# A two-layer encoder trunk: projections and outputs 512 columns at a time, and an unused matmul per attention tick

## The diff under test

Layer 0's input projection (for both halves) and the outputs of both layers take blocks of 512 columns (a first block of 416) instead of 256, each loaded as two halves of the depth. One matmul covers a block and accumulates over both loads, so there are half as many matmuls of twice the width, and one evacuation reads a whole block. The number of ticks of these parts and their costs in the plan stay the same. Where the attention runs beside the picks (the second half of layer 0, both halves of layer 1), TensorE does one further 128x448 matmul per tick, into columns of the `valued` bank that nothing reads; it stands ahead of the wait for ScalarE's copy of the turned weights. Layer 1's projection is as it was.

```diff
@@ class Ahead
-            for i in range(2):
-                g = 2 * n + i
-                if g >= 2:
-                    pe.wait_ge(self.emptied, g - 1)
-                for k in range(KD):
-                    last = self.nc.tensor.matmul(b.bank[g % 2][:, 0:cols], b.hT_ahead[:, k, i * P:(i + 1) * P],
-                                                 b.ahead_slots[n % 2][:, k, 0:cols], start=(k == 0), stop=(k == KD - 1))
-                    if k == KD - 1:
-                        last.then_inc(self.filled, 1)
-                    if k % AHEAD == AHEAD - 1:
-                        yield
...
+                if n > 0 and not upper:
+                    pe.wait_ge(self.emptied, 2 * n - 1 + i)
+                for j in range(KD // 2):
+                    last = self.nc.tensor.matmul(b.bank[i][:, 0:cols], b.hT_ahead[:, upper * KD // 2 + j, i * P:(i + 1) * P],
+                                                 self.slot(c)[:, j, :], start=(upper == 0 and j == 0),
+                                                 stop=(upper == 1 and j == KD // 2 - 1))
+                    if j == KD // 2 - 1 and upper:
+                        last.then_inc(self.filled, 1)
+                    elif j == KD // 2 - 1 and i == 1:
+                        last.then_inc(self.used, 1)
+                    yield
...
+def wide_part(nc, b, kit, w, blocks, reader, evacuate, beside=None):
...
+    def pe_program(pe):
+        for c in range(n_loads):
+            n, upper = divmod(c, 2)
+            lo, hi = blocks[n]
+            pe.wait_ge(kit.landed[c % SLOTS], there[c])
+            for i in range(2):
+                g = 2 * n + i
+                if not upper and g >= 6:
+                    pe.wait_ge(s_emptied, filled0 + g - 5)
+                for j in range(deep):
+                    last = nc.tensor.matmul(b.bank[2 + g % 6][:, 0:hi - lo], b.hTh[:, upper * deep + j, i * P:(i + 1) * P],
+                                            slot(c)[:, j, :], start=(upper == 0 and j == 0), stop=(upper == 1 and j == deep - 1))
+                if upper:
+                    last.then_inc(s_filled, 1)
+                elif i == 1:
+                    last.then_inc(s_used, 1)
+                yield
+        yield
...
+AB_BLOCKS = [(0, OFF_BQ)] + [(OFF_BQ + n * BANK, OFF_BQ + (n + 1) * BANK) for n in range(3)]
...
@@ def attention_part
-                pe.wait_ge(s_turn_read, seen + m + 1)
                 if m >= 2:
                     pe.wait_ge(s_divided, seen + m - 1)
+                if filled:
+                    nc.tensor.matmul(valued[m % 2][:, A_V:BANK], b.ident[:, :], b.causal[:, 0:BANK - A_V], start=True, stop=True)
+                pe.wait_ge(s_turn_read, seen + m + 1)
...
@@ def output_part
-    return product_part(nc, b, kit, chunks, groups, ["dve"] * len(groups), evacuate, early=True)
+    return wide_part(nc, b, kit, w, blocks, "dve", evacuate)
...
@@ def trunk
-                                   [] if half else [(b.skewed[:, :, :], rel_rows)]),
+                                   [] if half else [(b.skewed[:, :, :], rel_rows)], half > 0),
...
-                    attention_part(nc, b, kit, half, units_c(), True, b.scratch_c),
+                    attention_part(nc, b, kit, half, units_c(), True, b.scratch_c, filled=True),
```

More of the change, by code:

```diff
@@ L64 @@
 LEAD = 8
-AHEAD = 2
 FIRST_SS = (0, 1, 30, 31)
@@ L434, in __init__, with slot, load @@
         self.landed = [st.sem(f"ahead_landed{i}") for i in range(2)]
-        self.cuts = [0, COLS, OFF_BQ] + [OFF_BQ + n * COLS for n in range(1, 7)]
-        self.n_chunks = len(self.cuts) - 1
+        self.used = st.sem("ahead_used")
+        self.n_chunks = 2 * len(AB_BLOCKS)
         self.tiles = half_tiles(1)
-    def load(self, pool, n):
+    def slot(self, c):
+        lo, hi = AB_BLOCKS[c // 2]
+        return self.b.ahead_slots[c % 2][:, 0:KD // 2 * (hi - lo)].rearrange("p (k n) -> p k n", k=KD // 2)
+    def load(self, pool, c):
         w = self.ins["w_in_ab"][0].rearrange("(k p) n -> p k n", p=P)
[L441 to L444, removed]
+        n, upper = divmod(c, 2)
+        lo, hi = AB_BLOCKS[n]
+        if c >= 2:
+            if upper:
+                pool.wait_ge(self.filled, 2 * n)
+            else:
+                pool.wait_ge(self.used, n)
+        pool.dma_start(self.slot(c), w[:, upper * KD // 2:(upper + 1) * KD // 2, lo:hi]).then_inc(self.landed[c % 2], 16)
     def normalise(self, dve):
@@ L481, in project @@
         pe.wait_ge(self.copied, 4)
-        for n in range(self.n_chunks):
-            cols = self.cuts[n + 1] - self.cuts[n]
-            pe.wait_ge(self.landed[n % 2], 16 * (n // 2 + 1))
+        for c in range(self.n_chunks):
+            n, upper = divmod(c, 2)
+            cols = AB_BLOCKS[n][1] - AB_BLOCKS[n][0]
+            pe.wait_ge(self.landed[c % 2], 16 * (c // 2 + 1))
             for i in range(2):
-                g = 2 * n + i
-                if g >= 2:
-                    pe.wait_ge(self.emptied, g - 1)
-                for k in range(KD):
-                    last = self.nc.tensor.matmul(b.bank[g % 2][:, 0:cols], b.hT_ahead[:, k, i * P:(i + 1) * P],
-                                                 b.ahead_slots[n % 2][:, k, 0:cols], start=(k == 0), stop=(k == KD - 1))
-                    if k == KD - 1:
+                if n > 0 and not upper:
[5 more added lines that the diff above has]
+                    if j == KD // 2 - 1 and upper:
@@ L493, in project @@
                         last.then_inc(self.filled, 1)
-                    if k % AHEAD == AHEAD - 1:
-                        yield
+                    elif j == KD // 2 - 1 and i == 1:
+                        last.then_inc(self.used, 1)
+                    yield
     def empty(self, act):
         b = self.b
[L499 to L514, removed]
+        for c in range(self.n_chunks):
+            n, upper = divmod(c, 2)
+            for i in range(2):
+                for _ in range(KD // 2):
+                    yield
+                if upper:
+                    act.wait_ge(self.filled, 2 * n + i + 1)
+                    projected(b, 1, n, i, act, b.bank[i]).then_inc(self.emptied, 1)
@@ L584, in __init__ @@
         self.product = st.sems(f"{name}_product", "filled", "act_emptied", "dve_emptied", "dve_step")
+        self.wide = st.sems(f"{name}_wide", "filled", "used", "emptied", "dve_step")
+        self.wide_groups = 0
         self.products, self.emptied = 0, {"act": 0, "dve": 0}
@@ L734, in product_part, with slot, sp_program, reader_program @@
     return Part(cost + [1], pe_program, reader("act"), reader("dve"), sp_program, early)
+def wide_part(nc, b, kit, w, blocks, reader, evacuate, beside=None):
+    s_filled, s_used, s_emptied, s_dve_step = kit.wide
+    filled0, used0 = kit.wide_groups, kit.wide_groups // 2
+    kit.wide_groups += 2 * len(blocks)
+    deep = KD // 2
+    n_loads = 2 * len(blocks)
+    there = [kit.land(c % SLOTS, 1) for c in range(n_loads)]
+    def slot(c):
+        lo, hi = blocks[c // 2]
+        return b.slot_all[c % SLOTS][:, 0:deep * (hi - lo)].rearrange("p (k n) -> p k n", k=deep)
+    def sp_program(sp):
+        for c in range(n_loads):
+            n, upper = divmod(c, 2)
+            lo, hi = blocks[n]
+            if c >= SLOTS:
+                n_old, upper_old = divmod(c - SLOTS, 2)
+                if upper_old:
+                    sp.wait_ge(s_filled, filled0 + 2 * n_old + 2)
+                else:
+                    sp.wait_ge(s_used, used0 + n_old + 1)
+            sp.dma_start(slot(c), w[:, upper * deep:(upper + 1) * deep, lo:hi]).then_inc(kit.landed[c % SLOTS], 16)
+            if beside is not None:
+                beside.load(sp, c + 1)
+        for _ in range(2 * n_loads + 1):
+            yield
+    def pe_program(pe):
+        for c in range(n_loads):
+            n, upper = divmod(c, 2)
+            lo, hi = blocks[n]
+            pe.wait_ge(kit.landed[c % SLOTS], there[c])
+            for i in range(2):
+                g = 2 * n + i
[4 more added lines that the diff above has]
+                                            slot(c)[:, j, :], start=(upper == 0 and j == 0), stop=(upper == 1 and j == deep - 1))
+                if upper:
+                    last.then_inc(s_filled, 1)
+                elif i == 1:
+                    last.then_inc(s_used, 1)
+                yield
+        yield
+    def reader_program(eng):
+        steps = kit.steps(eng, s_dve_step) if reader == "dve" else None
+        yield
+        for c in range(n_loads):
+            n, upper = divmod(c, 2)
+            for i in range(2):
+                if upper:
+                    g = 2 * n + i
+                    eng.wait_ge(s_filled, filled0 + g + 1)
+                    evacuate(eng, steps, n, i, b.bank[2 + g % 6]).then_inc(s_emptied, 1)
+                yield
+    def dve_beside(dve):
+        beside.accumulate(dve)
+        for _ in range(2 * n_loads + 1):
+            yield
```

(32 more changed lines are left out.)

## What the kernel has to compute

```python
for l in range(DEPTH):                       # 2 layers
    mod = silu(c) @ ada_w[l] + ada_b[l]      # shifts, scales, gates
    h = rms_norm(x, norm_mix_g[l]) * (1.0 + sc_m) + sh_m
    # layer 0: h @ w_in_ab (1952 columns), 8 latent heads and 8 differential heads, @ w_out_ab
    # layer 1: h @ w_in_c (3072 columns), 16 heads with a relative bias, @ w_out_c
    x = x + g_m * y
    h = rms_norm(x, norm_ffn_g[l]) * (1.0 + sc_f) + sh_f
    x = x + g_f * peer_ffn(h, ...)           # rows of expert_u and expert_v gathered per pick
return rms_norm(x, final_norm_g)
```

## Where the time went without the edit

| what | value |
|---|---|
| time, median of 3 runs | 3320.02 us (3315.23 to 3326.71) |
| profiled execution, its own time | 3320.89 us |
| its span in the trace | 3319.1 us |
| PE busy | 2616.3 us (79%) |
| DVE busy | 2443.9 us (74%) |
| ACT busy | 1181.7 us (36%) |
| DMA, mean over the span | 376 GB/s, 1247.22 MB |
| mean granted clock of TensorE | 0.907 |

### Profiler output for the unedited kernel

How to read it: one execution, slowest core, us unless ns; L and a number is a source line. 1 busy time by engine, 2 the same in 40 slices (tenths; PEclk the granted TensorE clock), 3 DMA queues, 4 the chain that set the end, 5 groups by cost and what they waited for, 6 DMA issues and landing times. The chain is left out here.

```text
span 3319.1 us, 28908 instructions
## 1 busy us (share of the span) xinstructions
PE 2616.3 (79%) x8124; PEld 1454.3 (44%) x8124; DVE 2443.9 (74%) x5597; ACT 1181.7 (36%) x3354; POOL 1214.4 (37%) x1085
## 2 busy tenths in 40 slices
PE   5798788768868888777768888688877898777776
PEld 4575543335445443355444444365444444223222
DVE  7775788788877888766976888757866878754544
ACT  1141233368822333313822233315842233323222
POOL 0110245344334344322334345434333344434342
PEclk9899899988788999888788999898878999999999
DMA  8782799999999999999999999999999999999997
GB/s 323 271 290 90 272 421 412 378 356 341 352 380 414 395 420 415 414 381 366 382 370 419 397 421 418 407 415 381 371 366 372 401 401 410 421 422 401 422 421 323
DMA packets 266713, 1247.22 MB, mean 376 GB/s; under 512 B 20117, under 2 KB 106533, under 8 KB 135351
## 3 DMA queue, kind: packets, MB, share of 16 engines
q0 software_dynamic: 156064, 1106.97, 82.7%
q1 hardware_dynamic: 110482, 138.36, 11.6%
q10 hardware_dynamic: 8, 0.06, 0.0%
HBM read 1243.18 MB, written 7.36 MB: 377 GB/s over the span
## 5 line engine op out<-in xcount | busy, mean ns | idle before, releaser
L1553 PE MATMUL psum<-space 128*128 128x512 f32 x3128 | 1578.5, 644 | 422.8 <-ACT space L1597 378.8
L1687 POOL DMA_INDIRECT space<-in_peer_uv,expert x1024 | 1181.6, 1154 | 1842.3 <-PE psum L1553 1133.6
L1628 DVE CUSTOM_DVE_ANT_0 space<-space,h 128x1024 f32<-128x1024 f32 x1024 | 1246.7, 1222 | 635.8 <-DMA space<-in_peer_uv,expert 614.1
L1553 PEld LDWEIGHTS psum<-space 128*128 128x128 f32 x3128 | 603.3, 202 | 1165.5 <-issue 556.2
L1586 ACT ACTIVATE space<-space 128x2 f32<-128x2 f32 x512 | 103.9, 203 | 1508.7 <-DVE space L1628 1507.1
L713 PE MATMUL psum<-space 128*128 128x256 f32 (+2 forms) x1584 | 384.7, 402 | 84.9 <-DMA space<-in_w_in_c 44.2
L713 PEld LDWEIGHTS psum<-space 128*128 128x128 f32 x1584 | 314.2, 201 | 171.8 <-DMA space<-in_w_in_c 51.7
L1597 ACT ACTIVATE space<-ident,space 128x128 f32<-128x128 f32 x782 | 272.5, 387 | 10.8 <-PE psum L1553 8.8
L1231 PE MATMUL psum<-space 128*128 128x256 f32 x1024 | 262.5, 385 | 16.9 <-DMA space<-in_sub_keys_t 11.2
L1231 PEld LDWEIGHTS psum<-space 128*128 128x128 f32 x1024 | 197.8, 194 | 139.5 <-issue 116.2
L1589 ACT ACTIVATE space<-space,gate 128x1 f32<-128x1 f32 x1024 | 245.6, 287 | 16.8
(11 more groups left out here) (181 smaller groups left out, 1790.0 us busy)
## 6 DMA issues: line engine op xcount, KB each, us to landing
space<-in_peer_w_q SPq DMA_DIRECT2D x32, 1024.0 KB, 19.5
space<-in_ada_w SPq DMA_DIRECT2D x12, 2048.0 KB, 15.8
space<-in_ada_w POOLq DMA_DIRECT2D x24, 1024.0 KB, 5.6
space<-in_w_in_c SPq DMA_DIRECT2D x24, 1024.0 KB, 24.1
space<-in_peer_uv,expert POOLq DMA_INDIRECT x1024, 9.9
space<-in_w_out_ab SPq DMA_DIRECT2D x8, 1024.0 KB, 8.4
space<-skewed SPq DMA_DIRECT2D x32, 256.0 KB, 7.1
space<-in_w_out_c SPq DMA_DIRECT2D x8, 1024.0 KB, 25.3
```

The costliest lines, as they stand in the source:

```text
L1553: last = nc.tensor.matmul(b.bank[part][:, :], b.diag2[:, n % DIAGS, :], b.pairs[:, p % PAIRS, 1, part * BANK:(part + 1) * BANK], start=(p ...
L1628: dve.tensor_tensor_reduce(out=row, in0=row, in1=b.h[:, tile(q), :], scale=1.0, scalar=0.0, op0=ALU.mult, op1=ALU.add, accum_out=b.dots2[: ...
L1687: pool.indirect_dma_start(out=b.pair_rows[q % PAIRS], out_offset=None, in_=ins["peer_uv"], in_offset=bass.IndirectOffsetOnAxis(ap=b.expert ...
```

## On the chip

Run time stayed within half a per cent, down by 0.47%.

| what | before | after |
|---|---|---|
| time, median of 11 runs each | 3319.99 us (3311.12 to 3334.23) | 3306.36 us (3296.23 to 3313.54) |
| ratio | 1 | 0.9953 (95%: 0.9934 to 0.9972) |
| span of the profiled execution | 3319.1 us | 3294.4 us |
| mean granted clock | 0.907 | 0.930 |
| DMA packets | 266713 | 254358 |

The change saves 0.47%, or 13.6 us by the medians. The profiled execution after is the fastest of its eleven, so its trace shows 24.7 us; sizes are taken from ratios, places from traces.

A forecast was written before the change was run, and what follows sets the result against it. TensorE was taken to limit the lead before the first pick; beside the picks, gathers wait for VectorE's sums, and VectorE for attention's matmuls at a low clock. 3320 - 10 (lead) - 13 (attention) gave about 3297 us, range 3260 to 3326.

The forecast's parts named there:

- two terms: The sum's two savings: 10 us in the lead before the first pick, 13 us in the attention stages beside the picks.
- The added matmul lifts the clock and so shortens attention: Three attention stages beside the picks: 112 added matmuls, about 0.8 us each, should lift the clock and take back about 13 us.
- The lead ends 10 us earlier, since one record of 512 columns is cheaper than two of 256: Before the first pick: each merged pair saves 0.03 to 0.11 us, some 8 us in the projection ahead, about 10 us overall.
- The outputs lie under the picks and give little: Three outputs beside the picks: hidden under the picks, they give little; no time was counted for them.
- The strongest way to slower: Beside attention: clock stays low, half of 90 us added TensorE work delays VectorE's sums, giving 3355 us; slower 0.12.

## Afterwards

### Why the prediction was right in its time and wrong in two of its steps

The forecast was 3297 us (3260 to 3326) and faster; measured were 3306.36 us and a ratio of 0.9953 (0.9934 to 0.9972). Of its two terms one held in kind and one failed, and a gain that it had written off came. The nearness of the time is in part luck: the lead gave none of its 10 us, the outputs gave what had been put at little, and the fall was 13.6 us by the medians, not 23. The range also held the time of the kernel before.

**The main cause.** Two things save the time. The added matmul raises TensorE's granted clock beside attention, and the output weights, loaded 512 columns at a time, keep VectorE waiting less. With the added matmul alone the kernel took 0.9984 (0.9965 to 1.0003) of the time before, with the 512-column blocks alone 0.9985 (0.9970 to 1.0000), and with both 0.9953. Taken out of the whole, each costs about 0.3%.

**The added matmul lifts the clock and so shortens attention: held, through two large terms.** From 640 to 960 us the clock went from 0.79 to 0.90 and stayed at 0.80 with the wide blocks alone. What shows that TensorE's work does it is the same instruction at 16 columns in place of 448: the clock stays at 0.78 and the kernel is slower than before, 1.0058 (1.0035 to 1.0081). So the kernel loses some 19 us (0.0058 x 3320) by the insertion and gets back about 25 us (0.0074 x 3320) by the wider matmul and its clock, which leaves about 5. By the trace of the 16-column kernel, which is 20.5 us longer, 10.6 us lie in the three attention stretches, where VectorE waits longer for TensorE, and 11.2 in the output behind the first of them, where weights came late. Beside 512-column outputs that late load isn't there, and the added matmul is worth more: 0.9985 without it and 0.9953 (0.9934 to 0.9972) with it, about 11 us, by intervals that just touch. The forecast had 13 us for this term and didn't see that it is the small rest of bigger ones. Of the clock gate, the Trainium skill says in "TensorE: Matmul & The Clock Gate", Part 1, that "the default state is throttled, and activity releases the throttle"; the trace agrees, with 0.79 without and 0.90 with the added work, a mixture of the levels 1.2 and 2.4 GHz.

**The lead ends 10 us earlier, since one record of 512 columns is cheaper than two of 256: wrong.** In the lead's output at full clock 16 records of 256 columns take 3.72 us and 8 of 512 take 3.70 us. In the kernel before and then after, with the small matmuls for the modulation between them (start, us):

```profile
325.96 1.02 PE L401 MATMUL psum<-space,ones 128*1 128x512 f32 x2
326.91 3.72 PE L713 MATMUL psum<-space 128*128 128x256 f32 x16
```
```profile
327.32 1.02 PE L400 MATMUL psum<-space,ones 128*1 128x512 f32 x2
328.27 3.70 PE L780 MATMUL psum<-space 128*128 128x512 f32 x8
```

The projection ahead took 69.4 us before and 69.6 after. The forecast divided busy time by count over groups that sit in different surroundings: 0.279 us where narrow records alternate with attention's, against 0.45 us for wide ones in a dense run. That charges the alternation to the width, and the alternation stays: in the projection ahead a record of 512 columns took 51.7/96 = 0.539 us against 0.558 for two of 0.279, and the narrower first block gave that back. With the projection put back to 256 columns the kernel took 0.9942 (0.9916 to 0.9967), no more than with the whole change. Pick 0 started 4.3 us later with the change, but between 384.0 and 388.7 us over all the kernels traced, with the projection wide or not, so how much of that is the change's own is open. The Trainium skill's same page, section "Back-to-back issue gap", gives the gap of an isolated matmul of N columns as N/2.4 + 2.5 ns at full clock; by it two of 256 columns (218.3 ns) would be 1.2% dearer than one of 512 (215.8 ns), an estimate; the trace agrees that next to nothing is there, with 0.5% (3.72 against 3.70 us).

**The outputs lie under the picks and give little: wrong.** They lie on VectorE's path. VectorE takes dot products, sums and evacuations in one program order, and a gather waits until VectorE's sum has freed its slot; while VectorE waits for an output block, no slot comes free. From 640 to 2600 us it waited 35.6 us for output blocks before and 17.7 us after:

```profile
L1174 DVE TENSOR_TENSOR h<-psum,mod 128x256 f32<-128x256 f32 x24 | 10.1, 420 | 35.7 <-PE psum L713 35.6
```
```profile
L1247 DVE TENSOR_TENSOR h<-psum,mod 128x512 f32<-128x512 f32 x12 | 8.2, 687 | 17.7 <-PE psum L780 17.7
```

The forecast looked for waits from 640 to 1000 us and for attention's matmuls only; the two longest, 10.9 and 11.5 us, come with layer 1's outputs at 1687 and 2464 us. It is not the width of the matmuls, which costs nothing either way, and not only the later evacuation: with the added matmul and 256-column outputs that VectorE read as late as the wide ones, the kernel stayed at 0.9988 (0.9969 to 1.0006), although its waits for output blocks fell from 48.8 to 35.4 us. It is most likely the loads. With the added matmul, 512-column outputs, the projection at 256 columns, and only the output loads cut to 256 columns, so that a row is 1 KB and not 2 KB, the kernel went from 0.9942 to 0.9979 (0.9957 to 1.0002), issues on SyncE's queue blocked for up to 10.3 us again (1.0 with wide loads, 19.1 before), and VectorE's waits for output blocks rose from 18.5 to 34.3 us. As the two intervals overlap a little, the rows carry this as much as the ratios: in all five traces with 1 KB rows an issue of layer 1's output weights took 10.3 us or more at the longest, in all three with 2 KB rows 1.0 us or less. The cut also doubled the number of loads; but the kernels with 256-column outputs have as few loads as the wide ones and the same long issues.

**The two halves need each other in one place.** Together they gave more than the product of what each gave alone (0.9969), though the intervals leave that unsettled, and here is a reason. With the added matmul and outputs of 256 columns, attention in layer 0 ends sooner, but VectorE then waits 10.95 us for a block whose weights, the fourth load, had not landed. With 512-column outputs this wait isn't there: the longest before a block of that output was 3.8 us. Why the fourth load of 1 KB rows comes late in all three traces with the added matmul and 256-column outputs (it wasn't waited for in the kernel before) wasn't found.

**The strongest way to slower**, in the forecast, was that the clock stays low while the added work delays VectorE, at 35 us. The 16-column matmul shows this case with less added work: the clock stayed at 0.78, VectorE's waits for attention's matmuls from 640 to 960 us rose from 11.4 to 25.0 us, and the kernel took 1.0058 of the time before. With 448 columns the clock did rise.

### What to carry to other kernels

An unused matmul pays only if its work lifts the clock by more than its insertion costs; price both by running it narrow and wide. Before a wider matmul is credited with time, compare equal work in the same surroundings, back to back at the same clock, not busy time over count of different groups. When an engine that feeds a stream also evacuates a product, look for its waits over the whole span, and try loading that product's weights in wider rows.

### What the runs showed of the hardware

An unused f32 matmul of 16 columns, 112 times, made the three attention stretches 10.6 us longer in the trace (619.0 against 608.4 us), about 0.1 us each, at an unchanged clock and on an engine that was busy for 243.09 of 320 us beside the first of these attentions: the idle time of an engine that takes its work in order isn't free. And the issue of a 1 MB load of 1 KB rows held SyncE's queue for up to 19.1 us beside the gathers in the kernel before (up to 20.4 us in three others), while the same bytes in 2 KB rows held it for 1.0 us at most in three traces.
